# Second cross attention with spreads between score groups, and a router stage with separate counts

### What is the reference?

```python
def cross_attn(h, mk, mv, wq, wo):          # 4 heads of 256, 256 memory rows
    q = (h @ wq).reshape(bsz, seq, X_HEADS, X_HEAD_DIM)
    s = einsum('blhd,bmhd->bhlm', q, mk) * (X_HEAD_DIM ** -0.5)
    p = softmax(s, axis=-1)
    o = einsum('bhlm,bmhd->blhd', p, mv).reshape(bsz, seq, X_HEADS * X_HEAD_DIM)
    return o @ wo

def moe(h, rw, rb, w1, w3, w2):
    logits = t @ rw + rb
    top_v, top_i = top_k(logits, 2)
    gates = softmax(top_v, axis=-1)
    combine = sum(one_hot(top_i, 8) * gates[..., None], axis=1)
    for e in range(8):
        out = out + combine[:, e:e + 1] * swiglu(t, w1[e], w3[e], w2[e])
    return out
```

### Which lines change?

In the second layer the cross attention's groups are put in a new order (`attention_order`): each of the first four spreads follows a score group, and the projections of the values are dealt out one at a time. The first layer keeps its order. In both layers only two copies of half a query row are made instead of three of a whole one, one reciprocal serves all score groups, and ScalarE instead of VectorE scales the softmax weights. In the router stage one group of turned rows goes into the logit matmuls, a table load is put ahead, VectorE's steps for the three token groups are batched, the counts get a bank of their own behind the gather, `chosen0` is made from the ranks at once, and four of the six groups of turned `xT` rows go behind the gather. The gather uses banks 6 and 7, and the loop waits for the rest of the turned rows to be emptied inside its first expert. The diff, cut to its core:

```diff
+HTOK = ((0, 0), (1, 0), (2, 0), (0, 1), (1, 1), (2, 1))
+XTOK = ((0, 0), (0, 1), (2, 0), (2, 1), (1, 0), (1, 1))
...
+def attention_order(l):
+
+    if l == 0:
+        return [("S", 0), ("S", 1), ("S", 2), ("S", 3), ("q", 0), ("q", 1), ("v", (0, 1)), ("q", 2), ("q", 3), ("v", (2, 3)),
+                ("q", 4), ("q", 5), ("v", (4, 5)), ("P", 0), ("q", 6), ("q", 7), ("v", (6, 7))]
+    return [("S", 0), ("q", 0), ("S", 1), ("q", 1), ("S", 2), ("q", 2), ("S", 3), ("q", 3), ("v", (4,)), ("q", 4), ("v", (5,)),
+            ("q", 5), ("P", 0), ("q", 6), ("v", (6,)), ("q", 7), ("v", (7,))]
...
-    g += [("logit4",), ("ss", FFN_NORM[1]), ("logit",)] + [("htok", c, j) for c in range(3) for j in range(2)] + [("rank",)]
-    g += [("xtok", c, j) for c in range(3) for j in range(2)]
+    g += [("logit4",), ("htok",) + HTOK[0], ("ss", FFN_NORM[1]), ("logit",)] + [("htok",) + cj for cj in HTOK[1:]] + [("rank",)]
+    g += [("xtok",) + cj for cj in XTOK[:2]] + [("count",)] + [("xtok",) + cj for cj in XTOK[2:]]
...
-                pe.wait_ge(sem("q_copied"), 3 * l + 3)
-                for b in range(NB):
...
+                def spread(b):
+
+                    if b == 0:
+                        taken(pe, ("qs", l, 1))
+                    if b == 1:
+                        pe.wait_ge(sem("q_copied"), 2 * l + 2)
                     for j in range(2):
                         o = begin(("qb", l, b, j))
                         r = 2 * (b % 2) + j
                         end(("qb", l, b, j), mm(o, picked_row(r, b), qstok[32 * r:32 * r + NB, j * 512:(j + 1) * 512], start=True, stop=True))
-                    if b % 2 and (l == 0 or b >= 4):
-                        tokmajor(f"xv{l}", [b - 1, b])
-                    if b == 5:
...
+                for kind, i in attention_order(l):
+                    if kind == "S":
+                        scores(i // 2, i % 2)
+                    elif kind == "q":
+                        spread(i)
+                    elif kind == "v":
+                        tokmajor(f"xv{l}", i)
+                    else:
+                        weights_turned()
...
             o = begin(("logit4",))
             pe.wait_ge(sem("router_in"), 32)
             for i in range(2):
+                if i:
+                    turned_out("htok", hT, *HTOK[0], begin(("htok",) + HTOK[0]))
...
-                mm(o[0:n, c * NE:(c + 1) * NE], const("causal")[0:n, 0:n], picked[0:n, c, :], start=(c == 0), stop=True)
-            for c in range(3):
-                n = P if c < 2 else NB
-                ins = mm(o[:, 3 * NE:4 * NE], ones[0:n, :], picked[0:n, c, :], start=(c == 0), stop=(c == 2))
+                ins = mm(o[0:n, c * NE:(c + 1) * NE], const("causal")[0:n, 0:n], picked[0:n, c, :], start=(c == 0), stop=True)
             end(("rank",), ins)
-            tokens("xtok", xT)
-
-            for c in range(3):
-                for j in range(2):
-                    taken(pe, ("xtok", c, j))
+            for c, j in XTOK[:2]:
+                turned_out("xtok", xT, c, j, begin(("xtok", c, j)))
+
             pe.wait_ge(sem("picked_ready"), 2)
...
                     for d in range(4):
-                        ins = mm(psum[32 * d:32 * d + 32, 5 if j < 2 else 2, j % 2 * 256:j % 2 * 256 + 256], chosen0[0:n, c, 32 * j:32 * j + 32],
+                        ins = mm(psum[32 * d:32 * d + 32, 6 if j < 2 else 7, j % 2 * 256:j % 2 * 256 + 256], chosen0[0:n, c, 32 * j:32 * j + 32],
                                  htok[0:n, c, d * 256:(d + 1) * 256], start=(c == 0), stop=(c == 2), skip_group_check=True)
             ins.then_inc(sem("rows_gathered"), 1)
+            o = begin(("count",))
+            for c in range(3):
...
+                ins = mm(o[:, 0:NE], ones[0:n, :], picked[0:n, c, :], start=(c == 0), stop=(c == 2))
+            end(("count",), ins)
+            for c, j in XTOK[2:]:
+                turned_out("xtok", xT, c, j, begin(("xtok", c, j)))
             pe.wait_ge(sem("rounds_known"), 1)
             turns = pe.value_load(rounds[0:1, 2:3], min_val=1, max_val=3)
+            turned_last = [("xtok",) + cj for cj in XTOK]
+            early = [key for key in turned_last if G[key] % BANKS < 3]
+            late = [key for key in turned_last if G[key] % BANKS >= 3]
...
                     pe.wait_ge(sem("hg_ready"), turn * NE + (e + 1))
+                    if e == 0:
+                        for key in early:
+                            taken(pe, key)
...
+                    if e == 0:
+                        for key in late:
+                            taken(pe, key)
...
-                taken(act, ("qs", l, 0))
-                taken(act, ("qs", l, 1))
-                for r in range(1, 4):
-                    af(qstok[32 * r:32 * r + NB, :], qstok[0:NB, :], ACT.Copy).then_inc(sem("q_copied"), 1)
...
+                for j in range(2):
+                    taken(act, ("qs", l, j))
+                    af(qstok[64 + 32 * j:64 + 32 * j + NB, j * 512:(j + 1) * 512], qstok[32 * j:32 * j + NB, j * 512:(j + 1) * 512], ACT.Copy)\
+                        .then_inc(sem("q_copied"), 1)
...
+                for kind, i in attention_order(l):
+                    if kind == "S":
+                        exponents(i)
+                    elif kind == "v":
+                        memory_out(f"xv{l}", Vt, i)
+                    elif kind == "q" and i == 4:
+                        act.wait_ge(sem("row_stats"), 5 * l + 5)
+                        for c in range(8):
+                            ins = af(Pr[:, c // 2, c % 2, :], Pr[:, c // 2, c % 2, :], ACT.Copy, scale=rsum[:, c:c + 1])
+                            if c % 2:
+                                ins.then_inc(sem("p_ready"), 1)
+                    elif kind == "P":
+                        weights_out()
...
             cross(1)
+            af(small[:, 0:1], eps[:, 0:1], ACT.Sqrt, scale=1.0, bias=eps[:, 0:1])
             gains("xo1", "ffn", KT)
...
             act.wait_ge(sem("frs_ready"), 1)
-            tokens_out("htok", htok, frs)
+            tokens_out("htok", HTOK, htok, frs)
+            tokens_out("xtok", XTOK, xtok)
             act.wait_ge(sem("gap_ready"), 1)
             af(gt[:, :, 1:2], gt[:, :, 0:1], ACT.Exp).then_inc(sem("gap_exp"), 1)
-            tokens_out("xtok", xtok)
             act.sem_inc(sem("ys_low"), 1)
...
-                for b in range(NB):
-                    if b == NB // 2:
-
-                        for lt in range(2):
-                            for hp in range(2):
-                                key = ("S", l, lt, hp)
-                                taken(dve, key)
-                                c = 4 * lt + 2 * hp
-                                step(v.reciprocal(rsum[:, c:c + 2], rsum[:, c:c + 2]))
-                                for q in range(2):
-                                    ins = v.tensor_scalar(Pr[:, 2 * lt + hp, q, :], Pr[:, 2 * lt + hp, q, :], rsum[:, c + q:c + q + 1], None, ALU.mult)
-                                ins.then_inc(sem("p_ready"), 1)
...
+                for kind, i in attention_order(l):
+                    if kind == "S":
+                        maxima(i)
+                    elif kind == "q":
+                        if i == 4:
+                            for n in range(4):
+                                taken(dve, ("S", l, n // 2, n % 2))
+                            v.reciprocal(rsum[:, :], rsum[:, :]).then_inc(sem("row_stats"), 1)
+                        cache_scores(i)
...
-                step(v.max(mx[0:n, c, :], lg[0:n, c, :]))
-                step(v.max_index(idx[0:n, c, :], mx[0:n, c, :], lg[0:n, c, :]))
-                step(v.tensor_copy(idxf[0:n, c, :], idx[0:n, c, :]))
+                ins = v.max(mx[0:n, c, :], lg[0:n, c, :])
+            step(ins)
+            for c in range(3):
+                n = P if c < 2 else NB
+                ins = v.max_index(idx[0:n, c, :], mx[0:n, c, :], lg[0:n, c, :])
+            step(ins)
+            v.tensor_copy(idxf[:, 0:2, :], idx[:, 0:2, :])
+            step(v.tensor_copy(idxf[0:NB, 2, :], idx[0:NB, 2, :]))
...
-            for c in range(3):
-                n = P if c < 2 else NB
-                ins = v.tensor_copy(slot[0:n, c, :], rank[0:n, c * NE:(c + 1) * NE])
-            step(ins)
-
-            v.tensor_scalar(over[:, 0, :, :], slot[:, :, :], float(CAP), float((NE - 1) * CAP), ALU.is_gt, ALU.mult)
-            step(v.tensor_scalar(over[:, 1, :, :], slot[:, :, :], float(2 * CAP), float((NE - 1) * CAP), ALU.is_gt, ALU.mult))
-            v.tensor_tensor(over[:, 0, :, :], over[:, 0, :, :], over[:, 1, :, :], ALU.add)
-            step(v.tensor_tensor(slot[:, :, :], slot[:, :, :], base8.unsqueeze(1).to_broadcast([P, 3, NE]), ALU.add))
-            step(v.tensor_tensor(slot[:, :, :], slot[:, :, :], over[:, 0, :, :], ALU.add))
+            v.tensor_scalar(slot[:, 0:2, :].rearrange("p c e -> p (c e)"), rank[:, 0:2 * NE], 1.0, -1.0, ALU.mult, ALU.add)
```

(150 more changed lines are left out.)

23 lines of the change are left out of this document (4 added, 19 removed).

### Where does the old version spend its time?

How to read it: one execution, slowest core, us unless ns; L and a number is a source line. 1 busy time by engine, 2 the same in 40 slices (tenths; PEclk the granted TensorE clock), 3 DMA queues, 4 the chain that set the end, 5 groups by cost and what they waited for, 6 DMA issues and landing times. The chain is left out here.

```text
span 1449.7 us, 24604 instructions
## 1 busy us (share of the span) xinstructions
PE 1392.7 (96%) x10594; PEld 959.8 (66%) x10594; DVE 485.0 (33%) x1269; ACT 194.4 (13%) x393; POOL 125.8 (9%) x156
## 2 busy tenths in 40 slices
PE   7999999999999999999999999999999999999992
PEld 5888767788877888888888786673444444444431
DVE  3265676530272211412169626240110110110113
ACT  2121122201121100000011313130000000000001
POOL 3002423400010200000000101000000000000001
PEclk9999999999999999999999998999999999999996
DMA  9743654664485897434544545678999999999973
GB/s 272 243 137 104 174 148 151 236 230 157 160 287 175 285 398 230 145 125 138 174 146 145 196 147 193 265 305 324 381 407 404 419 405 405 418 405 405 418 297 101
DMA packets 165600, 367.99 MB, mean 254 GB/s; under 512 B 9251, under 2 KB 123195, under 8 KB 159200
## 3 DMA queue, kind: packets, MB, share of 16 engines
q1 hardware_dynamic: 139064, 288.93, 53.8%
q0 software_dynamic: 19264, 71.23, 14.2%
q10 hardware_dynamic: 7168, 6.30, 1.4%
HBM read 338.74 MB, written 28.49 MB: 253 GB/s over the span
## 5 line engine op out<-in xcount | busy, mean ns | idle before, releaser
L869 PE MATMUL psum<-hT,ring 128*128 128x264 f32 (+1 forms) x1008 | 230.9, 391 | 1.7 <-ACT hT L1479 1.1
L869 PE MATMUL psum<-arena,ring 128*128 128x264 f32 x992 | 224.0, 389 | 1.5 <-ACT arena L1646 0.8
L869 PEld LDWEIGHTS psum<-hT,ring 128*128 128x128 f32 (+1 forms) x1008 | 191.8, 191 | 38.5 <-issue 3.0
L869 PEld LDWEIGHTS psum<-arena,ring 128*128 128x128 f32 x992 | 189.0, 191 | 34.9 <-issue 1.2
L1416 PE MATMUL psum<-ring,arena 128*32 128x448 f32 x2112 | 200.6, 539 | 0.0
L1294 PE MATMUL psum<-hT,ring 128*128 128x264 f32 x704 | 157.1, 386 | 0.0
L1416 PEld LDWEIGHTS psum<-ring,arena 128*32 128x32 f32 x2112 | 68.1, 110 | 129.1 <-issue 128.4
L1294 PEld LDWEIGHTS psum<-hT,ring 128*128 128x128 f32 x704 | 133.7, 190 | 22.8
L1190 PE MATMUL psum<-ring,arena 128*128 128x256 f32 x512 | 115.3, 386 | 0.0
L1190 PEld LDWEIGHTS psum<-ring,arena 128*128 128x128 f32 x512 | 98.5, 194 | 18.9 <-issue 5.3
L1764 DVE TENSOR_TENSOR arena<-psum,rstd 128x264 f32<-128x264 f32 (+3 forms) x113 | 42.0, 392 | 194.0 <-PE psum L1294 110.9
(11 more groups left out here) (417 smaller groups left out, 1091.3 us busy)
## 6 DMA issues: line engine op xcount, KB each, us to landing
ring<-in_moe_w_dram SPq DMA_DIRECT2D x88, 896.0 KB, 14.5
arena<-in_moe_w_dram SPq DMA_DIRECT2D x40, 896.0 KB, 13.7
ring<-in_ffn_w_dram SPq DMA_DIRECT2D x30, 1024.0 KB, 5.1
ring<-in_moe_w_dram SPq DMA_DIRECT2D x28, 1024.0 KB, 18.5
ring<-in_w_in_even_dram SPq DMA_DIRECT2D x22, 1024.0 KB, 6.1
arena<-in_moe_w_dram SPq DMA_DIRECT2D x20, 1024.0 KB, 16.1
ring<-in_cache_mem_k_dram POOLq DMA_DIRECT2D x12, 1024.0 KB, 10.7
ring<-in_cache_mem_v_dram POOLq DMA_DIRECT2D x12, 1024.0 KB, 5.4
```

The source lines that it names most:

```text
L869: ins = mm(outs_[m][0:mw, 0:T], wv[:, k, m * mw:(m + 1) * mw], rhs(base + k), start=(base + k == 0), stop=(kc == len(chunks) - 1 and k == ...
```

### How fast was the old version?

| | before |
|---|---|
| three runs, us | 1445.71, 1460.74, 1456.47 (median 1456.47) |
| profiled execution, us | 1451.68 |
| its span, us | 1449.7 |
| TensorE matmul busy | 1392.7 us, 96% |
| VectorE busy | 485.0 us, 33% |
| ScalarE busy | 194.4 us, 13% |
| mean DMA rate | 254 GB/s |

### Faster or slower?

Change in run time: -0.49%.

| | before | after |
|---|---|---|
| median, us (20 runs each) | 1455.46 | 1448.15 |
| ratio, 95% interval | | 0.9951 [0.9935, 0.9966] |
| profiled execution's span, us | 1449.7 | 1446.8 |
| first layer's attention, query rows to sample scores, us | 42.90 | 42.27 |
| second layer's attention, the same stretch, us | 38.96 | 36.19 |

A forecast was written before the change was run, and what follows sets the result against it. The prediction took TensorE, busy 96% of the span, to bound the kernel; 6 (second attention) + 1 (first layer) + 4 (router) = 11 us off an average of 1453.7 gave about 1443 us, between 1433 and 1452.

The forecast's parts named there:

- That an earlier start of the loop comes off the end: Expert loop at the end: TensorE runs it without a gap, so every microsecond of earlier start should shorten the kernel.
- VectorE still paces the first four rounds, and spreads in pairs overlap less on TensorE, so I take 6 of the 8 us: Second cross attention: about 8 us of the spreads is waiting for VectorE to empty banks; the new order saves 6.
- The router, 6.3 us ahead of the gather and 2.3 given back, 4 net: Router stage: counts, four turned pieces and a table load leave the gather's path, 6.3 us; 2.3 return before the loop.
- the loop would hang on the late counts: Between gather and expert loop: the loop's bounds now depend on the late counts, part of the 2.3 us taken back.
- The first layer, 1 us through shorter copies: First layer's cross attention: the order stays, and shorter copies may give 1 us.
- The other side: Loop start: late counts and empty banks hold it 5 us more, cache reads hit weight loads; near 1460 us; slower 0.06.

### Why the predicted time held and the attention's share missed

The main cause of the measured gain, 7.1 us of 1455 (4.9 to 9.5), is that the expert loop, which TensorE bounds from its first matmul to the end, starts earlier. The stretches of the two profiles give 4.7 us to the router stage, 2.8 to the second layer's attention and 0.6 to the first layer's; the loop itself kept its length (465.4 us before, 465.6 after). Measured as times, the split is less sure than the whole: the router part alone gained 2.3 us (-0.6 to 5.1), and the change with the old attention order put back 2.2 (-1.0 to 5.5). The prediction said 11 us, 1443 us within 1433 to 1452; 1448 came out, within the range, with two thirds of the gain.

**That an earlier start of the loop comes off the end: right.** With the router part alone the loop took 464.7 us, so its length did not give the earlier start back. It is not quite without a gap: eight waits of its second line for VectorE sum to 1.8 us, before as after.

**"VectorE still paces the first four rounds, and spreads in pairs overlap less on TensorE, so I take 6 of the 8 us": the step that failed.** This step priced what the new order of the second attention takes from the spreads' waiting for VectorE. The stretch from the query rows to the sample tokens' scores fell by 2.8 us, from 38.96 to 36.19. The waiting was real, and so was its cure: with the old order alone put back the stretch was 39.4 us, against 36.2, while ScalarE still did the scaling. More was to be had than was counted, since the clock, at half for most of the spreads (0.50) and part of the projection behind them, had cost that projection 2.5 us as well (9.67 against 7.17). But VectorE held up nothing in the first four rounds; what ate the gain were three other terms:

- The spread of a sample token (its query row copied over all partitions; the tokens are numbered 0 to 7) is two matmuls in two row groups, and two tokens' spreads ran side by side in four: eight records in 1.14 us. In the trace the four matmuls of a pair begin within 0.02 us of one another. Taken one at a time, four records take 1.13. Eight singles instead of four pairs cost 4.2 us; dealing out the first layer one by one made that layer's stretch 4.9 us longer, in which VectorE had time to spare. The prediction knew the effect and gave it part of 2 us. The Trainium skill's TensorEngine Tiling (Array Packing), Key Properties, says that different tiles can execute weight loads and matmuls in parallel; the starts and the two times agree with that.
- Token 6's spread waited 1.2 us for VectorE, because token 5's stood behind a projection and reached VectorE 1.9 us after it had run dry.
- After that wait the next projection took 5.4 us instead of 3.7, at a granted clock of 0.68: part of it ran at the lower of the clock's two levels. The fall came in three of the four profiles with this wait and not in the one where the wait was taken away; what decides between the four is not shown.

The account closes: 8.4 us of waiting (12.7 us for the spreads before, where four pairs of tokens need 4.3) and 2.5 of clock were to be had; the three terms took 7.1, and score groups and projections that begin in smaller pieces 1.1 more, which leaves the 2.8.

With token 5's spread and the projection exchanged, the last two terms vanished, tokens 4 and 5 overlapped, and the stretch was 32.5 us: 6.4 less than before. That is the size that had been forecast, but by another sum. That kernel took 1441.2 us, 0.9892 of before [0.9874, 0.9911].

**The router, 6.3 us ahead of the gather and 2.3 given back, 4 net: the net came out at 4.7 in the profiles, with both halves larger.** The gather starts 8.3 us earlier after the first logit matmul. The one-hot matrix that it needs is finished 4.3 us earlier: the rank matmuls start 1.9 us earlier behind the early table load and the batched top-two steps, the counts no longer stand behind them (1.5), and VectorE has 0.9 us less to do in between. And the gather no longer waits 4 us behind turned rows, which before had taken 5.26 us at a clock of 0.52 and take 2.84 for the same work at full clock. The prediction priced the counts and four turned pieces by their rows, 1.54 and 3.5 us, without the clock, which was at half in most of both; at a whole clock they take 0.93 and 1.91. So about 3 us of the old stage were clock, behind an idle wait of 1.64 us, and no profile of the new stage has that fall ahead of the gather. That is one profile of before; if other executions of it lack the fall, the stage's gain is smaller there, which the 2.3 us of the router part alone leaves open. Behind the gather 3.6 us come back: counts 0.9, turned pieces 1.9, and idle time up from 1.25 to 2.1. The misses, 2.0 us ahead and 1.3 behind, cancel for the most part, so the net was met with some luck. The forecast that the loop would hang on the late counts was right: with the counts ahead of the gather, gather to loop fell by 2.0 us and the whole stretch from logits to loop by 1.35. With all turned rows ahead instead, the stretch was 1.3 us longer, and the loop still waited for the counts.

**The first layer, 1 us through shorter copies:** 0.6 us; the first pair of spreads there took 1.76 us before and 1.14 after.

**The other side**, a loss of 5 us at the loop's start by late counts and cache reads, did not come: the late counts cost about 1.35 us, and the loop's length shows no collision.

Left open: why the clock falls behind the wait of token 6 in some executions and not in all, and how much of the gain from exchanging the spread and the projection, beyond the 3.65 us of this stretch, is its own; the output projection behind the attention ran 1.7 us quicker in that run, as it did in three other runs, with the old order and with the new. Open too is how often the kernel before has the low clock in its router stage.

### What carries over to other kernels?

When small matmuls in different row groups run side by side, keep them neighbours when the order is loosened: a group that is moved out alone takes as long as the pair. In a ring of banks, give the engine that empties them its next piece ahead of a long matmul that it doesn't need, or the wait returns one round later. What a loop's entry reads from a register belongs ahead of the work that can cover its delay. Before the length of a matmul row is taken as a price, read its clock: 5.26 us of turned rows were 2.84 us of work.

### What did the runs show of the hardware?

- From the last step of the loop's bounds on VectorE to the first matmul of the loop 2.4 to 2.7 us passed in the six profiles with late counts (978.55 to 981.16 in the changed kernel; 981.66 to 984.03 with the rows ahead; 978.65 to 981.39 with the router part alone). With the counts ahead of the gather the bounds were known early, and TensorE's 0.99 us of waiting was for ScalarE to empty the turned rows.
- In the kernel before, the table load ahead of the router's square root took 1.28 us, and the activation followed 0.01 us behind it. The Trainium skill's ScalarE: Activation LUTs, What ACT_TABLE_LOAD costs, gives 1283 ns for the load, and the trace agrees.
- In the kernel before, the clock was at half (0.50) for most of the twelve spread groups that waited for VectorE, and stayed there into the projection behind them, which then needed 9.67 us for work that takes 7.17.
- Four small matmuls in four row groups began within 0.02 us of one another and took 1.14 us together; two took 1.13.
